# Two column forms of the expert matmuls: which goes first in each half of a weight pair, and in the down products

## The chip, the cores and the metric

The kernel runs on 1 core of one Trainium2 chip. The metric is the device time of one execution in microseconds (us): from the first to the last instruction of the program. Each kernel is run several times, and the median counts.

## The reference, cut to what matters

The program computes two transformer-like blocks over 256 tokens of 1024 features. The change lies in the last part of the second block, a mixture of experts: each token goes to two of eight experts, and an expert is a SwiGLU layer with 3584 hidden features.

```python
def _moe(h, w_router, w_gate, w_up, w_down):
    logits = jnp.einsum('td,de->te', xf, w_router, preferred_element_type=F32)
    top_logits, top_idx = lax.top_k(logits, TOP_K)
    gates = jax.nn.softmax(top_logits, axis=-1)
    ...
    hid = jax.nn.silu(lax.ragged_dot(xs, w_gate, group_sizes)) * lax.ragged_dot(xs, w_up, group_sizes)
    ys = lax.ragged_dot(hid, w_down, group_sizes)
    ys = ys * gates.reshape(-1)[order][:, None].astype(ys.dtype)
    out = jnp.zeros_like(xf).at[tok_sorted].add(ys)
```

All numbers are float32. The gates and the return to the tokens are not touched.

## The kernel before, in words

`experts_first` takes the first 96 tokens of each expert. For one expert the tokens are gathered and transposed into `xgT`, and then come up products (gate and up weights, 1024 to 3584) and down products (3584 to 1024). The weights of the eight experts come by DMA in pieces of 2 MB, 21 for one expert, into a ring of seven slots (`landed` waits for a piece, `give_back` returns a slot with the next matmul that ends).

The tokens are the stationary operand of TensorE and the weights stream by. Since 96 tokens fill only a part of the array's 128 columns, they are split in 64 and 32, and each part is computed in a form that puts several products beside each other in the array:

- the **wide form** (`pair_wide` L2796, `down_wide` L2853) has 64 tokens, in two column groups of 64: one takes the gate, the other the up weights (or two halves of the down weights), 512 columns each;
- the **narrow form** (`pair_narrow` L2812, `down_narrow` L2863) has 32 tokens, in four column groups of 32, 256 columns each.

A third shape of the array is the transpose of a finished hidden chunk (`turn_chunk` L2827, 128 by 128) and that of the next expert's tokens (`gather` L2756).

The 3584 hidden features are seven chunks of 512. Six of them go as three pairs (`pair`), and a pair has two halves, the first and the second 512 rows of its gate and up weights; sums run on in the accumulator banks from one half to the other. The seventh chunk goes alone, with one half. In the code before, a first half runs wide, then narrow, and a second half narrow, then wide; after the narrow products of a second half come the transposes of the pair before. The seventh chunk runs wide, then narrow. Behind it stand the transposes of chunks 5 and 6 (numbers 4 and 5), the next expert's `gather`, and the transpose of the seventh chunk itself (number 6). Then come the down products of the seven chunks: wide first for even chunks, narrow first for odd ones, so that two neighbours touch with the same form.

The order on every engine is the order of the program text; nothing is rearranged by a scheduler. TensorE's order is set by the loops of `pair` and `down`. ScalarE reads a finished gate sum and applies Silu (`silu_wide` L2894, `silu_narrow` L2900) and copies the transposed chunks out of the banks (`copy_turned` L2888). VectorE multiplies by the up sum (`times_wide` L2973, `times_narrow` L2980). After the last down product, ScalarE and VectorE copy the expert's rows into `ys`: first the wide bank behind the wait on `down64` (L2920, L3043), then the narrow one behind the wait on `down32` (L2923, L3046). Of the first seven experts `ys` leaves by DMA; the last expert's rows go back to the tokens by the matmuls of `scatter` (L2836), which wait for these copies.

One matmul of the program is two passes in the trace (float32), so the trace's counts are twice those of the instruction order.

Of the kernel before, what the change touches and what calls it, by code (L numbers as in the profile page):

```python
# [2637 lines left out]
NC = EF // BANK  # L2638
LOADS = 3 * NC
PAIRS = NC // 2  # L2640
# [31 lines left out]
def pair_slot(core, i):  # L2672
    return core.ring[:, slot_of(core, i), :].rearrange("p (k n) -> p k n", n=BANK if 4 * PAIRS <= i < 2 * NC else DM)


def experts_first(core, a, r, xn, gain):
# [36 lines left out]
    @core.block.sync  # L2713
    def _(sp):
        for n in range(SLOTS, NE * LOADS):
            e, i = n // LOADS, n % LOADS
            if i == SLOTS + 6 and e + 1 < NE:

                if e == 0:
                    sp.wait_ge(rows_spread, 16 * 2 * NT)  # L2720
                else:
                    sp.wait_ge(gathered, 2 * e + 2)
                sp.dma_start(taken[0:FIRST, :], core.expert_in[(e + 1) * FIRST:(e + 2) * FIRST, :])\
                  .then_inc(taken_in, 16)
            sp.wait_ge(core.weights_used, used0 + n - SLOTS + 1)
            sp.dma_start(pair_slot(core, i), pair_weight(a, e, i)).then_inc(core.landed[slot_of(core, i)], 16)

    @core.block.tensor
    def _(pe):
        def landed(e, i):  # L2730
            s = slot_of(core, i)
            pe.wait_ge(core.landed[s], landed0[s] + 16 * (3 * e + i // SLOTS))
# [32 lines left out]
        def pair(e, p):  # L2765


            chunks = range(2 * p, min(2 * p + 2, NC))
            halves = 2 if p < PAIRS else 1
            if p == 0:  # L2770
                pe.wait_ge(xg_ready, e + 1)
            for half in range(halves):
                i = 4 * p + 2 * half
                landed(e, i)
                landed(e, i + 1)
                w = [pair_slot(core, i), pair_slot(core, i + 1)]
                for form in (pair_wide, pair_narrow)[::-1 if half else 1]:
                    for c in chunks:
                        form(e, c, w, half, halves)
                    if half and form is pair_narrow and p:  # L2780
                        for c in range(2 * p - 2, 2 * p):
                            turn_chunk(e, c)
                pending[0] += 2
# [34 lines left out]
        def turn_chunk(e, c):  # L2818
            g = NC * e + c
            pe.wait_ge(hid64, g + 1)  # L2820
            pe.wait_ge(hid32, g + 1)
            if c >= 2:
                pe.wait_ge(hidT_ready, g - 1)
            elif e:
                pe.wait_ge(hidT_ready, g - 2 * c)
            for k in range(4):
                mm = pe.transpose(turn_out[c % 2][:, k * P:(k + 1) * P], hid[g % 4][:, k * P:(k + 1) * P], ident)  # L2827
                give_back(mm)
            mm.then_inc(turned, 1)
# [11 lines left out]
        def down(e, c):  # L2841
            pe.wait_ge(hidT_ready, NC * e + c + 1)
            landed(e, 2 * NC + c)
            w = pair_slot(core, 2 * NC + c)
            for form in (down_wide, down_narrow)[::1 if c % 2 == 0 else -1]:
                form(c, w)
            pending[0] += 1

# [34 lines left out]
    @core.block.scalar  # L2883
    def _(act):
        for e in range(NE):
            def copy_turned(c):
                act.wait_ge(turned, NC * e + c + 1)
                nc.scalar.copy(hidT[:, 4 * c:4 * c + 4, :], turn_out[c % 2][:, :].rearrange("p (k t) -> p k t", t=P))                      .then_inc(hidT_ready, 1)  # L2888

            def silu_wide(g):  # L2890
                act.wait_ge(gate64, g + 1)
                if g >= 2:
                    act.wait_ge(hid64, g - 1)
                nc.scalar.activation(sil[g % 2][upper, 0:BANK], wide_of(g % NC)[lower, :], ACT.Silu).then_inc(silu64, 1)  # L2894

            def silu_narrow(g):
                act.wait_ge(gate32, g + 1)
                if g >= 2:
                    act.wait_ge(hid32, g - 1)
                nc.scalar.activation(sil[g % 2][upper, BANK:BANK + 256], narrow_of(g % NC)[lower, :], ACT.Silu)\  # L2900
                  .then_inc(silu32, 1)

            for p in range(PAIRS):
                g = NC * e + 2 * p
                silu_narrow(g)
                silu_narrow(g + 1)
                if p:
                    copy_turned(2 * p - 2)
                    copy_turned(2 * p - 1)
                silu_wide(g)  # L2910
                silu_wide(g + 1)
            silu_wide(NC * e + NC - 1)
            silu_narrow(NC * e + NC - 1)
            copy_turned(NC - 3)
            copy_turned(NC - 2)
            copy_turned(NC - 1)
            act.wait_ge(down64, e + 1)
            if e:
                act.wait_ge(rows_written, 16 * e)
            nc.scalar.copy(ys[0:64, 0:BANK], y_wide[lower, :])  # L2920
            act.wait_ge(down32, e + 1)
            for q in range(2):
                last = nc.scalar.copy(ys[64:96, q * 256:(q + 1) * 256], y_narrow[quarter[q], 0:256])  # L2923
            last.then_inc(ys_by_scalar, 1)
# [26 lines left out]
    def _(dve):  # L2951
# [72 lines left out]
        for e in range(NE):  # L3024
            for p in range(PAIRS + 1):
                chunks = [NC * e + c for c in range(2 * p, min(2 * p + 2, NC))]
                for form in (times_narrow, times_wide)[::1 if p < PAIRS else -1]:
                    for g in chunks:
                        if g >= 4:
                            dve.wait_ge(turned, g - 3)  # L3030
                        form(g)
                if p == 1 and e + 2 == NE:
                    places(gated, r.gate, e + 1)
                if p and e == NE - 1:
                    add_fetched((p - 1) // 2, (p - 1) % 2)
                    if p == PAIRS:
                        add_fetched(1, 1)
            if e + 1 < NE:
                take_gathered(e + 1)
            dve.wait_ge(down64, e + 1)  # L3040
            if e:
                dve.wait_ge(rows_written, 16 * e)
            dve.tensor_copy(ys[0:64, BANK:DM], y_wide[upper, :])  # L3043
            dve.wait_ge(down32, e + 1)
            for q in range(2, 4):
                last = dve.tensor_copy(ys[64:96, q * 256:(q + 1) * 256], y_narrow[quarter[q], 0:256])  # L3046
            last.then_inc(ys_by_vector, 1)
# [412 lines left out]
```

## Time and profile before

| what | value |
|---|---|
| median of 3 runs | 1897.29 us (1896.97 to 1898.74) |
| the profiled execution: its own time | 1897.27 us |
| the profiled execution: span from first to last instruction | 1895.5 us |
| TensorE matmuls busy | 1837.6 us (97%) |
| VectorE, ScalarE, GpSimd busy | 413.7, 282.7, 95.2 us |
| moved from HBM | 482.82 MB, 262 GB/s over the span |
| experts, 960 to 1880 us: TensorE busy, granted clock, mean share of the 16 DMA engines | 918.92 of 920 us, 1.00, 0.98 |

The span is the time between the first and last recorded instruction; the execution's own time has some 1.8 us around it. The experts take the second half of the span. There TensorE and the DMA engines are both all but full, so the question of a change here is which of the two the others wait for, and what happens at the seams of TensorE's work.

### The profile page before, as it was taken

The page shows a single profiled execution, that of the slowest core. Times are in us where ns is not written, and L with a number is a line of the kernel's source. Part 1 is how long each engine was busy: PE and PEld are TensorE (multiplying, and loading weights), DVE is VectorE, ACT ScalarE, POOL GpSimd, SP SyncE. Part 2 cuts the span into 40 slices and gives each one's busy share as a digit, 9 for nine tenths or more (in the row PEclk, how much of TensorE's full clock was granted, in tenths as well). Part 3 has the DMA queues.
Part 4 walks back from the last instruction along what each step waited for, and adds up shares of the span by engine and source line. Part 5 has one row for each costly group of instructions (what it writes and reads, how often), then busy time and mean ns, then how long its engine had stood idle before and what let it go on. Part 6 is the DMA issues. An engine that isn't in the chain of part 4 may idle for free.

```text
span 1895.5 us, 28413 instructions
## 1 busy us (share of the span) xinstructions
PE 1837.6 (97%) x12772; PEld 918.2 (48%) x12772; DVE 413.7 (22%) x825; ACT 282.7 (15%) x569; POOL 95.2 (5%) x141
## 2 busy tenths in 40 slices
PE   7999999999999999999889999999999999999997
PEld 4576654456644454557544444443444434444443
DVE  3633323214510000236231010110101101011021
ACT  1200230223310000233201010110101101001011
POOL 0210000005100000024000000000000000000000
PEclk9999999999999999999989999999999999999999
DMA  9632217544224352532659999999999999999992
GB/s 338 211 131 90 85 61 242 176 169 144 79 89 177 122 189 84 179 134 89 233 195 390 407 384 409 390 388 393 386 407 376 398 389 389 407 373 406 395 404 92
DMA packets 169555, 492.87 MB, mean 260 GB/s; under 512 B 14587, under 2 KB 24076, under 8 KB 169173
## 3 DMA queue, kind: packets, MB, share of 16 engines
q1 hardware_dynamic: 161639, 472.52, 66.4%
q0 software_dynamic: 3632, 12.98, 1.9%
q10 hardware_dynamic: 4158, 5.49, 0.9%
q8 instruction: 103, 1.69, 0.4%
q14 instruction: 23, 0.19, 0.0%
HBM read 482.82 MB, written 13.00 MB: 262 GB/s over the span
## 4 chain that ended last, share of the span: by engine, by line
PE 91%; DMA 4%; DVE 3%; issue 1%; ACT 1%; POOL 0%; ACTq 0%; DVEq 0%; POOLq 0%; SPq 0%
PE bank L1262 32%; PE bank L2796 21%; PE bank L2812 10%; PE bank L2853 10%; PE bank L2863 5%; DMA shift_rows<-ring 2%; DMA ring<-shift_rows 1%; PE bank L2827 1%; PE bank L607 1%; PE bank L532 1%; PE bank L1274 1%; PE bank L1823 1%; PE bank L1809 1%; POOL work L515 0%; PE bank L2760 0%
## 5 line engine op out<-in xcount | busy, mean ns | idle before, releaser
L1262 PE MATMUL bank<-ring,work 128*128 128x512 f32 (+4 forms) x1632 | 673.1, 571 | 17.1 <-ACT work L1476 3.6
L1262 PEld LDWEIGHTS bank<-ring,work 128*128 128x128 f32 x1632 | 305.4, 191 | 355.3 <-issue 321.1
L2796 PE MATMUL bank<-ring,work 128*64 128x512 f32 x1792 | 391.6, 594 | 0.7 <-DVE work L2964 0.7
L2796 PEld LDWEIGHTS bank<-ring,work 128*64 128x64 f32 x1792 | 126.0, 137 | 247.1 <-issue 246.2
L2812 PE MATMUL bank<-ring,work 128*32 128x256 f32 x3584 | 200.0, 380 | 0.0
L2853 PE MATMUL bank<-ring,work 128*64 128x512 f32 x896 | 199.3, 596 | 0.0
L2812 PEld LDWEIGHTS bank<-ring,work 128*32 128x32 f32 x3584 | 113.5, 110 | 97.1 <-issue 25.9
L2853 PEld LDWEIGHTS bank<-ring,work 128*64 128x64 f32 x896 | 61.6, 137 | 120.8 <-issue 120.8
L2980 DVE TENSOR_TENSOR work<-work,bank 32x256 f32<-32x256 f32 x112 | 46.9, 419 | 334.4 <-ACT work L2900 321.1
L2863 PE MATMUL bank<-ring,work 128*32 128x256 f32 x1792 | 103.3, 381 | 0.0
L2863 PEld LDWEIGHTS bank<-ring,work 128*32 128x32 f32 x1792 | 55.1, 110 | 58.8 <-issue 25.9
L2973 DVE TENSOR_TENSOR work<-work,bank 64x512 f32<-64x512 f32 x56 | 38.7, 692 | 179.3 <-ACT work L2894 179.3
L2900 ACT ACTIVATE work<-bank 64x256 f32<-64x256 f32 x56 | 18.5, 370 | 351.6 <-PE bank L2812 351.6
L3043 DVE COPY work<-bank 64x512 f32<-64x512 f32 x8 | 5.5, 693 | 279.5 <-PE bank L2853 279.5
L2894 ACT ACTIVATE work<-bank 64x512 f32<-64x512 f32 x56 | 32.9, 588 | 187.8 <-PE bank L2796 187.8
L2920 ACT COPY work<-bank 64x512 f32<-64x512 f32 x8 | 4.6, 580 | 278.7 <-PE bank L2853 278.7
L2939 POOL DMA_DIRECT2D expert_rows<-work x7 | 3.6, 519 | 779.3 <-DVE work L3046 779.3
L2448 DVE SCALAR_TENSOR_TENSOR work<-bank,work 128x512 f32<-128x512 f32 (+1 forms) x12 | 8.5, 706 | 142.0 <-PE bank L1262 142.0
L532 PE MATMUL bank<-work,ring 128*128 128x256 f32 x128 | 30.6, 402 | 5.0 <-DVE ring L965 5.0
L1274 PEld LDWEIGHTS bank<-work 128*128 128x128 f32 x224 | 26.4, 141 | 13.7 <-issue 13.2
L2827 PE MATMUL bank<-work 128*128 128x128 f32 x224 | 31.1, 279 | 0.4 <-DVE work L2980 0.4
L2090 POOL TENSOR_TENSOR work<-work 128x512 f32<-128x512 f32 x4 | 5.1, 1270 | 524.1 <-ACT work L2034 524.1
(372 smaller groups left out, 1162.8 us busy)
## 6 DMA issues: line engine op xcount, KB each, us to landing
ring<-in_moe_w_gate SPq DMA_DIRECT2D x56, 2048.0 KB, 12.9
ring<-in_moe_w_up SPq DMA_DIRECT2D x56, 2048.0 KB, 10.6
ring<-in_moe_w_down SPq DMA_DIRECT2D x56, 2048.0 KB, 13.8
ring<-in_w_in SPq DMA_DIRECT2D x20, 2048.0 KB, 8.3
ring<-in_w_out SPq DMA_DIRECT2D x6, 2048.0 KB, 8.1
ring<-in_dense_w_gate SPq DMA_DIRECT2D x5, 2048.0 KB, 7.8
ring<-in_dense_w_up SPq DMA_DIRECT2D x5, 2048.0 KB, 7.8
ring<-in_dense_w_down SPq DMA_DIRECT2D x5, 2048.0 KB, 7.7
```

What stands on the lines that cost most here:

```text
L532: mm = pe.matmul(banks(j)[:, 0:SEQ], w[:, n, pair * P:(pair + 1) * P], uT[:, n, :], start=(n == 0), stop=(n == KD - 1))
L607: mm = pe.matmul(banks(j)[own, head(h)], left[own, tt, h, :], right[own, tt, h, :], start=True, stop=True)
L1262: mm = pe.matmul(banks(j)[:, 0:width], x[:, k0 + kt, tt * P:(tt + 1) * P], w[:, kt, c0:c0 + width], start=first and n == 0, stop=last and ...
L1274: mm = pe.transpose(core.banks(j)[:, n * P:(n + 1) * P], src[:, tt, k * P:(k + 1) * P], core.ident)
L2796: mm = pe.matmul(out[rows, :], xgT[:, half * tiles + k, 0:64], w[n][:, k, cols], start=(half == 0 and k == 0), stop=last)
L2812: mm = pe.matmul(out[quarter[q], :], xgT[:, half * tiles + k, 64:96], w[q // 2][:, k, cols], start=(half == 0 and k == 0 and c % 2 == 0), ...
L2827: mm = pe.transpose(turn_out[c % 2][:, k * P:(k + 1) * P], hid[g % 4][:, k * P:(k + 1) * P], ident)
L2853: mm = pe.matmul(y_wide[half, :], hidT[:, 4 * c + k, 64:128], w[:, k, n * BANK:(n + 1) * BANK], start=first, stop=last)
L2863: mm = pe.matmul(y_narrow[quarter[q], 0:256], hidT[:, 4 * c + k, 0:32], w[:, k, q * 256:(q + 1) * 256], start=first, stop=last)
L2894: nc.scalar.activation(sil[g % 2][upper, 0:BANK], wide_of(g % NC)[lower, :], ACT.Silu).then_inc(silu64, 1)
L2973: dve.tensor_tensor(hid[g % 4][upper, :], sil[g % 2][upper, 0:BANK], wide_of(g % NC)[upper, :], ALU.mult)\
L2980: last = dve.tensor_tensor(hid[g % 4][0:32, (q - 2) * 256:(q - 1) * 256], sil[g % 2][quarter[q], BANK:BANK + 256], narrow_of(g % NC)[quart ...
```

## The change

The order of the two forms is turned round everywhere in the experts. A first half now runs narrow, then wide, and a second half wide, then narrow. The seventh chunk runs narrow, then wide, and the down products narrow first for even chunks and wide first for odd ones. ScalarE and VectorE take the finished sums in the new order. The transposes of the pair before still stand behind the narrow products of the second half, which are now the last of the pair. No instruction is added or taken away, and no wait; the copies into `ys` keep their order (wide bank first).

```diff
@@ pair (TensorE)
-                for form in (pair_wide, pair_narrow)[::-1 if half else 1]:
+                for form in (pair_narrow, pair_wide)[::-1 if half else 1]:
                     for c in chunks:
                         form(e, c, w, half, halves)
                     if half and form is pair_narrow and p:
@@ down (TensorE)
-            for form in (down_wide, down_narrow)[::1 if c % 2 == 0 else -1]:
+            for form in (down_wide, down_narrow)[::-1 if c % 2 == 0 else 1]:
                 form(c, w)
@@ experts_first (ScalarE)
             for p in range(PAIRS):
                 g = NC * e + 2 * p
+                silu_wide(g)
+                silu_wide(g + 1)
                 silu_narrow(g)
                 silu_narrow(g + 1)
                 if p:
                     copy_turned(2 * p - 2)
                     copy_turned(2 * p - 1)
-                silu_wide(g)
-                silu_wide(g + 1)
+            silu_narrow(NC * e + NC - 1)
             silu_wide(NC * e + NC - 1)
-            silu_narrow(NC * e + NC - 1)
@@ experts_first (VectorE)
-                for form in (times_narrow, times_wide)[::1 if p < PAIRS else -1]:
+                for form in (times_wide, times_narrow)[::1 if p < PAIRS else -1]:
```

TensorE's instructions of the up products of the second expert, in the order before (L2796 wide, L2812 narrow, L2827 transposes; a row is a run of equal instructions):

```order
L2796 MATMUL bank<-ring,work 64x512 x16
L2812 MATMUL bank<-ring,work 32x256 x64
L2796 MATMUL bank<-ring,work 64x512 x32
L2812 MATMUL bank<-ring,work 32x256 x64
L2827 MATMUL bank<-work 128x128 x8
L2796 MATMUL bank<-ring,work 64x512 x32
L2812 MATMUL bank<-ring,work 32x256 x64
L2827 MATMUL bank<-work 128x128 x8
L2796 MATMUL bank<-ring,work 64x512 x32
L2812 MATMUL bank<-ring,work 32x256 x32
L2827 MATMUL bank<-work 128x128 x8
```

The same place in the order after:

```order
L2812 MATMUL bank<-ring,work 32x256 x32
L2796 MATMUL bank<-ring,work 64x512 x32
L2812 MATMUL bank<-ring,work 32x256 x64
L2796 MATMUL bank<-ring,work 64x512 x32
L2812 MATMUL bank<-ring,work 32x256 x32
L2827 MATMUL bank<-work 128x128 x8
L2812 MATMUL bank<-ring,work 32x256 x32
L2796 MATMUL bank<-ring,work 64x512 x32
L2812 MATMUL bank<-ring,work 32x256 x32
L2827 MATMUL bank<-work 128x128 x8
L2812 MATMUL bank<-ring,work 32x256 x32
L2796 MATMUL bank<-ring,work 64x512 x16
```

The wide products lie in four runs in both orders, the narrow ones in four runs before and in six after, and the transposes now have narrow products on both sides, except behind the seventh chunk, where wide products come ahead of them.

TensorE at the end of the last expert, its last down products and the `scatter` matmuls, before:

```order
L2863 MATMUL bank<-ring,work 32x256 x32
L2853 MATMUL bank<-ring,work 64x512 x16
L2863 MATMUL bank<-ring,work 32x256 x32
L2853 MATMUL bank<-ring,work 64x512 x16
L2863 MATMUL bank<-ring,work 32x256 x16
L2836 MATMUL bank<-work 128x512 x4
```

And after:

```order
L2853 MATMUL bank<-ring,work 64x512 x16
L2863 MATMUL bank<-ring,work 32x256 x32
L2853 MATMUL bank<-ring,work 64x512 x16
L2863 MATMUL bank<-ring,work 32x256 x32
L2853 MATMUL bank<-ring,work 64x512 x8
L2836 MATMUL bank<-work 128x512 x4
```

The last product of an expert was narrow and is now wide; the down products lie in four wide and four narrow runs in both orders.

## Rows read from the trace of the kernel before

**Rows 1.** The page, part 4: shares of the chain of work that ended last.
```profile
PE 91%; DMA 4%; DVE 3%; issue 1%; ACT 1%; POOL 0%; ACTq 0%; DVEq 0%; POOLq 0%; SPq 0%
```
**Rows 2.** Busy time by stretch, 960 to 1880 us; columns as in its first line.
```profile
core 0: us, PE busy (x) PEld busy (x) DVE busy (x) ACT busy (x) POOL busy (x), PEclk, DMA share, GB/s
960.00:1880.00 920.00, 918.92 (x8345) 385.90 (x8347) 115.54 (x240) 91.52 (x190) 11.45 (x15) 1.00 0.98 379
```
**Rows 3.** TensorE's waits inside the experts: us in total, times, longest us.
```profile
PE bank L2796 <- DVE work L2964: 0.7, 1, 0.7
...
PE bank L2827 <- DVE work L2980: 0.4, 1, 0.4
```
**Rows 4.** Timeline of TensorE, merged by runs: start us, us, engine, line, shapes, passes.
```profile
1104.62 7.11 PE L2812 MATMUL bank<-ring,work 128*32 128x256 f32 x128
1111.66 1.09 PE L2827 MATMUL bank<-work 128*128 128x128 f32 x8
1112.68 13.95 PE L2796 MATMUL bank<-ring,work 128*64 128x512 f32 x64
1126.57 7.12 PE L2812 MATMUL bank<-ring,work 128*32 128x256 f32 x128
...
1148.52 3.66 PE L2812 MATMUL bank<-ring,work 128*32 128x256 f32 x64
1152.11 1.09 PE L2827 MATMUL bank<-work 128*128 128x128 f32 x8
...
1153.70 0.60 PE L2827 MATMUL bank<-work 128*128 128x128 f32 x4
1154.23 3.65 PE L2853 MATMUL bank<-ring,work 128*64 128x512 f32 x16
1157.82 3.66 PE L2863 MATMUL bank<-ring,work 128*32 128x256 f32 x64
1161.41 7.09 PE L2853 MATMUL bank<-ring,work 128*64 128x512 f32 x32
1168.43 3.66 PE L2863 MATMUL bank<-ring,work 128*32 128x256 f32 x64
...
1226.50 1.09 PE L2827 MATMUL bank<-work 128*128 128x128 f32 x8
```
**Rows 5.** L2726, the loads of the expert weights: from issue to landing.
```profile
DMA to landing us min/median/max: 7.6/12.4/18.8
```
**Rows 6.** The narrow line: duration of one in ns, min/median/max, weight loads and matmuls.
```profile
L2812 PEld LDWEIGHTS bank<-ring,work x3584: 105/110/111, 968.8 to 1840.8; 128*32 128x32 f32 x200
L2812 PE MATMUL bank<-ring,work x3584: 378/379/404, 968.8 to 1841.1; 128*32 128x256 f32 x200
```
**Rows 7.** Timeline of the end of the last expert; in brackets the idle time before.
```profile
1878.85 1.93 PE L2863 MATMUL bank<-ring,work 128*32 128x256 f32 x32
...
1879.02 0.69 DVE L3043 COPY work<-bank 64x512 f32<-64x512 f32 x1 [33.60 <-PE bank L2853]
...
1880.85 0.86 DVE L3046 COPY work<-bank 32x256 f32<-32x256 f32 x2 [1.14 <-PE bank L2863]
...
1881.77 3.71 PE L2836 MATMUL bank<-work 96*128 96x512 f32 x8 [0.99 <-DVE work L3046]
```
**Rows 8.** Timeline behind the seventh chunk of rows 4: ScalarE and VectorE.
```profile
1152.21 0.38 ACT L2900 ACTIVATE work<-bank 64x256 f32<-64x256 f32 x1 [3.01 <-PE bank L2812]
...
1152.68 0.85 DVE L2980 TENSOR_TENSOR work<-work,bank 32x256 f32<-32x256 f32 x2 [2.69 <-ACT work L2900]
```
**Rows 9.** The page, part 5: the wide form's multiply and Silu; busy us, mean ns.
```profile
L2973 DVE TENSOR_TENSOR work<-work,bank 64x512 f32<-64x512 f32 x56 | 38.7, 692 | 179.3 <-ACT work L2894 179.3
...
L2894 ACT ACTIVATE work<-bank 64x512 f32<-64x512 f32 x56 | 32.9, 588 | 187.8 <-PE bank L2796 187.8
```
**Rows 10.** Timeline behind the seventh chunk of the last expert: TensorE and VectorE.
```profile
1841.36 1.09 PE L2827 MATMUL bank<-work 128*128 128x128 f32 x8
...
1841.93 0.85 DVE L2980 TENSOR_TENSOR work<-work,bank 32x256 f32<-32x256 f32 x2 [2.58 <-ACT work L2900]
...
1842.88 0.30 PE L2827 MATMUL bank<-work 128*128 128x128 f32 x1 [0.42 <-DVE work L2980]
```

## The prediction, made before the run

> **What bounds the kernel now.** I read the chain of work that ended last first: TensorE holds 91% of it [rows 1]. In the stretch of the experts TensorE is busy 918.92 of 920 us at a granted clock of 1.00 (the 2.4 GHz level), and the DMA engines are busy 0.98 of it [rows 2]. Two units are full, so the list of TensorE's waits has to say which one leads. It shows two waits in the whole stretch, 0.7 us at its start and 0.4 us behind a transpose, both on VectorE [rows 3]. None is on a weight load.
>
> How much room the loads have can be estimated. From one expert's transposes to the same place in the next are 1226.50 - 1111.66 = 114.84 us [rows 4], for 21 loads: 5.47 us a load, so a slot of the ring of seven comes round in 38.3 us. A half pair uses it for some 10.5 us (a wide run of 7.02 and a narrow one of 3.5 [rows 4]), and the slowest load took 18.8 us from issue to landing [rows 5]. About 9 us are left. So TensorE leads: every us that its sequence grows or shrinks in the experts is one of the kernel, and a growth gives the loads more room.
>
> The other thing to see is in the timeline of TensorE's runs [rows 4]: what a run costs beyond its passes. A narrow run of 128 passes takes 1111.66 - 1104.62 = 7.04 us until the next run starts; one of 64 takes 1152.11 - 1148.52 = 3.59. Two of 64 take 7.18, so cutting one run in two costs 0.14 us. For the wide form, 64 passes take 1126.57 - 1112.68 = 13.89 and 32 take 1168.43 - 1161.41 = 7.02, so a cut costs 0.15 us. The 0.14 is there whether transposes follow (1148.52) or wide products do (1157.82 to 1161.41, also 3.59). Part of it is the first pass, which runs 404 ns where the usual is 379 [rows 6]; the rest is the gap until the next form may start.
>
> **The change, part by part.**
>
> *Runs of TensorE.* The change adds no instruction. Per expert the passes lie like this before: wide 32, 64, 64, 64; narrow 128, 128, 128, 64; down products wide 16, 32, 32, 32 and narrow 64, 64, 64, 32. After: wide 64, 64, 64, 32; narrow 64, 128, 64, 64, 64, 64; down products narrow 32, 64, 64, 64 and wide 32, 32, 32, 16. The wide runs stay eight, the narrow ones become ten from eight. The reason is where the transposes stand: before, they lay between narrow and wide products, at a seam that was there anyway. Now narrow products stand on both sides of them, so they cut two narrow runs that would join (second pair's end with third pair's start, third pair's end with the seventh chunk). Cost: 2 cuts x 8 experts x 0.14 us = 2.24 us, all of it on the path, since nothing but TensorE's own order stands around it. That the kernel's very last run is wide instead of narrow moves this by 0.01 us only (0.15 for 0.14), and such a run of eight products takes as long to its end: a narrow one lasts 1.93 us [rows 7], a wide run of 8 passes comes to 3.65 - 8 x 0.215 = 1.93 us (0.215 us a pass from the runs of 64 and 32 [rows 4]).
>
> TensorE's mode change is also a subject of the Trainium skill: TensorEngine Tiling (Array Packing), Key Properties, says that a switch of the tiling mode drains the engine, and TensorE: Matmul & The Clock Gate, Step-by-step: what each phase is for, puts a drain at about 128 cycles. At 2.4 GHz that would be an estimated 0.053 us a cut, so 0.85 us in place of 2.24, and a sum of 1.6 us; the rows show 0.14, and I go by the rows.
>
> *Seams that before does not have.* Two kinds are new: transposes followed by narrow products (three per expert, 24 in all), and wide products followed by transposes (one per expert). For the second, the nearest row is the wide run's own surplus of 0.15; a narrow run costs the same in front of transposes as in front of wide products, so I take 0 more, with 0.05 x 8 = 0.4 us either way. For the first, the lowest bound is that the two extra narrow runs of an expert, both of which stand right behind transposes, start for free: then the 2.24 fall away. The highest is that their four weight loads, 0.11 us each [rows 6], go one after the other instead of side by side: 0.33 us x 24 = 7.9 us. I take the row of a narrow run, 0.14, since behind wide products and in front of either follower it does not vary; the ends go into the range by their chances.
>
> *The seventh chunk.* Transposes 4 and 5 and the next tokens' gather follow it, and then transpose 6, which needs the seventh chunk's own Silu and product. Let S be the start of transpose 4. TensorE itself gets to transpose 6 at S + 1.59 (1153.70 - 1152.11 [rows 4]). Before, narrow came last: Silu starts at S + 0.10, the product ends at S + 1.42 [rows 8]. After, wide comes last: 0.10, Silu 0.588, hand-over 0.09 (from the end of Silu to 1152.68 [rows 8]), product 0.692 [rows 9]: S + 1.47. From the product's end to the transpose are 0.10 us (1842.88 less 1842.78 [rows 10]), so S + 1.57, and 0.02 us of cover are left. I take 0; if the hand-overs are 0.05 longer it is 0.03 x 7 = 0.2 us. In the last expert no gather stands between, TensorE waits already (S + 1.52 [rows 10]), and it becomes S + 1.57: +0.05 us.
>
> *The end of the last expert.* Before, the wide bank was copied (0.69 us on VectorE) while the narrow products ran, and behind them only the 0.86 us of narrow copies stood before `scatter` [rows 7]. After, the wide products are last. VectorE and ScalarE both wait on `down64` first, with the narrow copies queued behind, so the wide copy falls behind the last product as well: +0.69 us, on the path. For the first seven experts the same delay hits only the DMA of the rows and, 10 us later, the next expert's first use of these banks, which covers it.
>
> *The rest* costs nothing. Slots are given back at the same points of TensorE's sequence, give or take one pass, and the loads have the 9 us. In the pairs, Silu, products and copies are some 2 to 3 us behind a run, and who needs them is a run of 3.5 us or more later.
>
> Sum: 2.24 + 0.05 + 0.69 = 2.98 us. The profiled execution took 1897.27 us, the median is 1897.29, so the sum goes on either alike: **1900.3 us**, 0.16% slower.
>
> A measurement of this kernel can tell about 0.2% from no change, 3.8 us, so the line lies at 1901.1; the forecast counts as within it, with 0.8 us to spare.
>
> **The rivals.**
>
> *A dear seam (slower).* If a narrow run behind transposes starts later than one behind wide products, every expert pays three times. It decides from 0.8 / 24 = 0.034 us a seam. With a third of the bound (0.11 us, one weight load more in the open) it gives 2.6 us more, 1902.9 us; the whole bound gives 1908.2. For it: this seam is in no row. Against it: the first pass of a narrow run never shows more than 404 ns [rows 6], and loads of the four column groups lie beside other work everywhere else.
>
> *A free seam (no loss).* Transposes followed by narrow products might cost nothing of the 0.14, because the four small loads of the next run slip in beside the transposes. Then only 0.74 remain: 1898.0 us. Against it: transposes followed by wide products show a gap too; a run of 8 takes 1.02 us to the next, one of 4 takes 0.53 [rows 4], twice 0.53 being more than 1.02.
>
> *The seventh chunk waits.* If Silu and product of the wide form start later than S + 0.10, TensorE waits at transpose 6 in every expert; 0.1 us late gives 0.08 x 7 = 0.6 us more, 1900.9 us.
>
> *The order helps where no row shows it,* such as a better spacing of slot returns and loads. With no wait on a load there is nothing to win but noise: 1897 us or less.
>
> **How the numbers follow.** The forecast has 0.70, of which 0.07 lie above 1901.1 by the spread of runs (1896.97 to 1898.74 before). The dear seam has 0.12, all slower. The free seam has 0.08, the seventh chunk 0.07 (0.02 of it slower), the unseen help 0.03, half of it faster by the whole 3.8 us, rounded up to 0.02. So slower 0.07 + 0.12 + 0.02 = 0.21, faster 0.02, within 0.77. The range reaches down to the free seam, 1898.0, and up to a seam dearer by 0.09 us (24 x 0.09 = 2.2), 1902.5.
>
> **What would show it.** In the timeline after, narrow runs of 64 passes behind transposes should take 3.59 us to the next run; the stretch from one expert's transposes to the next expert's should be 114.84 + 0.28 = 115.12 us; transpose 6 should have no idle time before it in seven experts; TensorE should wait about 1.7 us before `scatter` instead of 0.99. The prediction is wrong if the runs behind transposes are longer or shorter than 3.59, if TensorE waits for a load anywhere, or if the loss lies outside the experts.

## The result, and the profile after

The changed kernel takes 1902.24 us (median of 10 runs, 1898.24 to 1903.59) against 1897.46 us of the kernel before (10 runs, 1894.32 to 1899.29): ratio 1.0022, 95% interval 1.0013 to 1.0032. A second set gave 1900.41 us (12 runs) against 1897.54 us, ratio 1.0018 (1.0008 to 1.0028). The forecast was 1900.3 us, a ratio of 1.0016, in a range of 1898.0 to 1902.5. Both intervals lie above 1, so the change is a loss, of some 0.2%. (A ratio is estimated from all runs of its set and is not the quotient of the two medians.)

The page of the changed kernel, its span and its first line of busy us (share of the span, instructions):

```profile
span 1898.5 us, 28413 instructions
...
PE 1841.1 (97%) x12772; PEld 916.2 (48%) x12772; DVE 413.6 (22%) x825; ACT 282.7 (15%) x569; POOL 96.3 (5%) x141
```

The profiled execution took 1900.3 us, 3.0 more than that of before, and the forecast sum was 2.98. That these two agree is luck: as the parts below show, a term that was missed and an earlier start of the experts cancel.

One expert in TensorE's timeline of the changed kernel, to be held against [rows 4]:

```profile
1092.71 7.11 PE L2812 MATMUL bank<-ring,work 128*32 128x256 f32 x128
1099.76 13.95 PE L2796 MATMUL bank<-ring,work 128*64 128x512 f32 x64
1113.64 3.66 PE L2812 MATMUL bank<-ring,work 128*32 128x256 f32 x64
1117.23 1.09 PE L2827 MATMUL bank<-work 128*128 128x128 f32 x8
1118.25 3.66 PE L2812 MATMUL bank<-ring,work 128*32 128x256 f32 x64
1121.85 13.95 PE L2796 MATMUL bank<-ring,work 128*64 128x512 f32 x64
...
1143.93 7.09 PE L2796 MATMUL bank<-ring,work 128*64 128x512 f32 x32
1150.95 1.10 PE L2827 MATMUL bank<-work 128*128 128x128 f32 x8
...
1152.55 0.60 PE L2827 MATMUL bank<-work 128*128 128x128 f32 x4
...
1232.35 1.09 PE L2827 MATMUL bank<-work 128*128 128x128 f32 x8
```

The narrow run of 64 behind transposes takes 1121.85 - 1118.25 = 3.60 us to the next run, like every other of its length (3.59 in front of transposes, 1113.64 to 1117.23). The transposes take 1.02 us, as before. The wide run in front of transposes takes 7.02, as it did in front of narrow products. From one expert's transposes to the next's are 115.12 us, where [rows 4] have 114.84: the two cuts, 0.28 us.

The ends of the experts, first the kernel before (its first weight product; the last one is in [rows 7]):

```profile
961.83 1.08 PE L2796 MATMUL bank<-ring,work 128*64 128x512 f32 x4 [0.65 <-DVE work L2964]
```

then the changed kernel (first weight product, last down products, scatter):

```profile
960.12 1.07 PE L2812 MATMUL bank<-ring,work 128*32 128x256 f32 x16 [0.65 <-DVE work L2964]
...
1877.65 3.65 PE L2853 MATMUL bank<-ring,work 128*64 128x512 f32 x16
1883.03 5.40 PE L2836 MATMUL bank<-work 96*128 96x512 f32 x8 [1.73 <-DVE work L3046]
```

The experts, from the first weight product to the end of the last one, take 1881.30 - 960.12 = 921.18 us; before, 1880.78 - 961.83 = 918.95. That is +2.23. The pause before scatter is 1.73 us instead of 0.99, +0.74. VectorE's copies show why: the wide one now stands behind the last product, in front of the narrow ones.

```profile
1881.41 0.69 DVE L3043 COPY work<-bank 64x512 f32<-64x512 f32 x1 [35.45 <-PE bank L2853]
1882.12 0.86 DVE L3046 COPY work<-bank 32x256 f32<-32x256 f32 x2
```

And scatter takes 5.40 us instead of 3.71 [rows 7], with the same eight passes: +1.69, which was not in the sum. The busy time by stretch of the changed kernel (the columns are in its first line) has the granted clock there, last but two:

```profile
core 0: us, PE busy (x) PEld busy (x) DVE busy (x) ACT busy (x) POOL busy (x), PEclk, DMA share, GB/s
1883.00:1884.20 1.20, 1.17 (x3) 0.68 (x4) 0.00 (x0) 1.18 (x2) 0.00 (x0) 1.00 0.00 0
1884.20:1888.40 4.20, 4.20 (x6) 1.35 (x4) 1.28 (x2) 1.25 (x3) 0.00 (x0) 0.59 0.03 10
1884.50:1887.50 3.00, 3.00 (x5) 1.30 (x4) 1.28 (x2) 0.38 (x1) 0.00 (x0) 0.50 0.02 5
```

Some 1.2 us into scatter, behind the longer pause, the granted clock falls to 0.50 (the 1.2 GHz level); the 0.59 of the longer stretch takes in the rise at its end. Against these +4.7 us stands a part that has nothing to do with the change: all that comes before the experts. The experts' gather starts at 954.14 us in the profile of before and at 952.47 us here, -1.67. Over all the profiles below, that same point, with the same code ahead of it, lies anywhere between 952.33 and 958.17 us. So two single executions can't be compared by their totals, while the stretch of the experts repeats: it is 921.18 us in both profiles of the changed kernel.

### The profile page after: what moved, and what is told of

Its sections match the earlier page's. It is cut to its first block, busy times and chain, and to the rows that moved or that the text cites. A ratio compares the mean times of both kernels' runs of the same rounds, so it can differ in the third digit from the quotient of the medians.

```text
span 1898.5 us, 28413 instructions
## 1 busy us (share of the span) xinstructions
PE 1841.1 (97%) x12772; PEld 916.2 (48%) x12772; DVE 413.6 (22%) x825; ACT 282.7 (15%) x569; POOL 96.3 (5%) x141
## 3 DMA queue, kind: packets, MB, share of 16 engines
q8 instruction: 103, 1.69, 0.4%
## 4 chain that ended last, share of the span: by engine, by line
PE 91%; DMA 4%; DVE 3%; issue 1%; ACT 1%; POOL 0%; SPq 0%; ACTq 0%; DVEq 0%; POOLq 0%
PE bank L1262 32%; PE bank L2796 21%; PE bank L2812 11%; PE bank L2853 10%; PE bank L2863 5%; DMA shift_rows<-ring 2%; DMA ring<-shift_rows 1%; PE bank L2827 1%; PE bank L607 1%; PE bank L532 1%; PE bank L1274 1%; PE bank L1823 1%; PE bank L1809 1%; DMA work<-in_mu_shift 1%; POOL work L515 0%
## 5 line engine op out<-in xcount | busy, mean ns | idle before, releaser
L2796 PE MATMUL bank<-ring,work 128*64 128x512 f32 x1792 | 391.6, 594 | 0.0
L2796 PEld LDWEIGHTS bank<-ring,work 128*64 128x64 f32 x1792 | 125.9, 137 | 250.7 <-issue 250.7
L2812 PE MATMUL bank<-ring,work 128*32 128x256 f32 x3584 | 203.3, 380 | 0.7 <-DVE work L2964 0.7
L2812 PEld LDWEIGHTS bank<-ring,work 128*32 128x32 f32 x3584 | 111.6, 110 | 97.3 <-issue 27.8
L2827 PE MATMUL bank<-work 128*128 128x128 f32 x224 | 31.1, 279 | 0.4 <-DVE work L2973 0.4
```

What stands on the lines that cost most here:

```text
L2796: mm = pe.matmul(out[rows, :], xgT[:, half * tiles + k, 0:64], w[n][:, k, cols], start=(half == 0 and k == 0), stop=last)
L2812: mm = pe.matmul(out[quarter[q], :], xgT[:, half * tiles + k, 64:96], w[q // 2][:, k, cols], start=(half == 0 and k == 0 and c % 2 == 0), ...
```

## The experiments

The questions were three: whether the cut runs, and nothing else about the new order, cost the 2.2 us; what the end costs; and whether the pause brings the clock down. Then, if a run costs 0.14 us wherever it stands, joining runs must give time back.

**The changed kernel once more** (no edit).

> The changed kernel once more, unedited, for a second profile and more timed runs. Theory A2 (formed on the profiles so far): experts 921.2 us from their first weight product to the end of the last one (before 918.95), pause of 1.73 us before scatter in every execution; scatter takes 3.71 us in most executions and 5.4 us in some, because the clock falls only where the pause lies badly. Rival D: the clock falls in scatter of this kernel every time. Ratio to before: A2 1.0016 to 1.0022, D 1.0025.

Measured: 1900.41 us, ratio 1.0018 (1.0008 to 1.0028). Its last down products and scatter:

```profile
1881.32 3.65 PE L2853 MATMUL bank<-ring,work 128*64 128x512 f32 x16
1886.70 3.71 PE L2836 MATMUL bank<-work 96*128 96x512 f32 x8 [1.73 <-DVE work L3046]
```

The pause is 1.73 us again, and scatter takes 3.71. So the clock doesn't fall there every time, and rival D (it falls in every execution) is out. The experts take 921.18 us, as in the first profile.

**The transposes at a seam.**

```diff
@@ pair, from the changed kernel
-                    if half and form is pair_narrow and p:
+                    if half and form is pair_wide and p:
                         for c in range(2 * p - 2, 2 * p):
                             turn_chunk(e, c)
@@ experts_first (ScalarE)
                 silu_wide(g)
                 silu_wide(g + 1)
-                silu_narrow(g)
-                silu_narrow(g + 1)
                 if p:
                     copy_turned(2 * p - 2)
                     copy_turned(2 * p - 1)
+                silu_narrow(g)
+                silu_narrow(g + 1)
```

> The changed order, but with the transposes of the pair before moved from behind the second half's narrow products to the seam between its wide and narrow ones (ScalarE's copies moved likewise), so that they cut no narrow run: eight narrow runs per expert again. Theory A (a run costs 0.14 us beyond its passes, whatever stands around it): 16 x 0.14 = 2.24 us less than the changed kernel, one expert's transposes to the next's 114.84 us again, narrow runs of 128 passes 7.04 us; the end of the last expert stays as in the changed kernel, so some 1900.0 us and 1.0013 of before. Rival B (the loss belongs to the new order of the forms itself, by waits or by slot returns, not to the cut runs): no change against the changed kernel, some 1902 us.

Measured: 1897.88 us, ratio 1.0005 (0.9993 to 1.0016). TensorE's timeline:

```profile
1112.38 1.09 PE L2827 MATMUL bank<-work 128*128 128x128 f32 x8
1113.40 7.11 PE L2812 MATMUL bank<-ring,work 128*32 128x256 f32 x128
1120.45 13.95 PE L2796 MATMUL bank<-ring,work 128*64 128x512 f32 x64
1134.33 1.10 PE L2827 MATMUL bank<-work 128*128 128x128 f32 x8
1135.36 7.11 PE L2812 MATMUL bank<-ring,work 128*32 128x256 f32 x128
...
1227.22 1.09 PE L2827 MATMUL bank<-work 128*128 128x128 f32 x8
...
1879.87 3.71 PE L2836 MATMUL bank<-work 96*128 96x512 f32 x8 [1.73 <-DVE work L3046]
```

The narrow runs are joined to 128 again, 7.05 us from transposes to wide products, and an expert takes 114.84 us. The experts together take 919.01 us in this profile, 2.17 less than the changed kernel. Rival B falls: with the same order of the forms, and only the place of the transposes different, the loss inside the experts is gone. The pause is 1.73 us and scatter 3.71 here. The median is 2.1 us under the 1900.0 expected, which had been worked out from the first median of the changed kernel, 1902.24; the interval reaches to 1.0016 and so doesn't exclude the 1.0013 expected. The finding rests on the stretch of the experts, not on the totals.

**The end alone.**

```diff
@@ down, from the kernel before
-            for form in (down_wide, down_narrow)[::1 if c % 2 == 0 else -1]:
+            for form in (down_wide, down_narrow)[::1 if c % 2 == 0 and (e, c) != (NE - 1, NC - 1) else -1]:
```

> The kernel before, with one edit: the very last down product (chunk seven of the last expert) runs narrow, then wide. It is the changed kernel's end alone. Theory A: the wide copy moves behind the last product (+0.69 us), TensorE waits 1.7 us instead of 0.99 before scatter, and that longer pause lets the granted clock fall during scatter, which then takes 5.4 us instead of 3.7: +2.4 us, 1899.9 us. Rival C (the lower clock in scatter of the changed kernel's profile has nothing to do with the pause, and comes and goes by itself): +0.7 us, 1898.2 us, scatter 3.7 us as often as before.

Measured: 1898.99 us (11 runs) beside 1897.31, ratio 1.0003 (0.9992 to 1.0015). Scatter in its profile:

```profile
1884.23 3.71 PE L2836 MATMUL bank<-work 96*128 96x512 f32 x8 [1.73 <-DVE work L3046]
```

The 0.74 us of pause is shown. The longer scatter that theory A asked for is not there in this profile. The ratio doesn't decide: 2.4 us would be 1.0013, inside its interval. The edit is also not quite the changed kernel's end alone, since it cuts one more run: the last two down products now go narrow, wide, narrow, wide where they went narrow, wide, narrow, and the experts take 919.10 us, 0.15 more than before, the price of one wide run.

**The pause filled**, in the changed kernel and in the one before.

```diff
@@ experts_first (TensorE), from the changed kernel
+        pe.matmul(narrow_out[0][:, 0:512], hidT[:, 0, :], hid[0][:, 0:512], start=True, stop=True)
+        pe.matmul(narrow_out[0][:, 0:256], hidT[:, 0, :], hid[0][:, 0:256], start=True, stop=True)
         scatter(NE - 1, 0, turn_out)
```

The kernel before got two products of 256 columns.

> The changed kernel, with two extra matmuls into an unused bank (768 columns, some 1.3 us, results not used) between the last down product and scatter, so that TensorE's pause there shrinks from 1.73 to some 0.4 us; scatter itself can start no earlier. Theory A (the pause lets the clock fall): granted clock 1.00 through scatter, scatter 3.7 us instead of 5.4, 1.7 us less than the changed kernel, some 1900.5 us. Rival C: scatter's time and the total do not change, some 1902 us.

> The kernel before, with two extra matmuls into an unused bank (512 columns, some 0.86 us) in its pause of 0.99 us before scatter. Theory A: its scatter already runs at the full clock (3.71 us in the profile), so nothing is to be had: 1897.3 us, within 0.3 us of before. Rival C (the clock falls there by itself in a part of the executions, in this kernel too): up to 1.7 us less on the median, and a narrower spread.

Measured: 1901.27 us and 1.0016 (1.0006 to 1.0027) for the changed kernel, 1896.88 us and 0.9996 (0.9985 to 1.0007) for the one before. Scatter takes 3.71 us in both profiles. The intervals are wider than the 1.7 us in dispute, so by their times these two tell nothing. Nor do the profiles decide, since scatter also takes 3.71 us in other profiles with the full pause.

**Longer pauses.** The kernel before with five or eight more ScalarE copies behind the wide one, in the last expert; one execution of each.

```diff
@@ experts_first (ScalarE), from the kernel before; five copies, the eight go on likewise
+            if e == NE - 1:
+                for t in [*hid, taken[:, 0:BANK], taken[:, BANK:DM]][0:5]:
+                    nc.scalar.copy(t[0:64, :], y_wide[lower, :])
             act.wait_ge(down32, e + 1)
```

> The kernel before, with five extra ScalarE copies (0.58 us each, into tiles no longer used) ahead of its narrow copies in the last expert: the pause before scatter grows from 0.99 to some 2.5 us. Theory A2 (the pause can let the clock fall, more surely the longer it is): scatter at the half clock in part, 4.5 to 7 us instead of 3.71. Rival C (the fall has nothing to do with the pause): scatter 3.71 us.

> The same with eight extra copies: a pause of some 4.2 us. Theory A2: scatter at the half clock in part or whole, 4.5 to 7.2 us instead of 3.71. Rival C: scatter 3.71 us.

Scatter with five more copies:

```profile
1881.03 3.68 PE L2836 MATMUL bank<-work 96*128 96x512 f32 x8 [2.07 <-ACT work L2926]
```

and with eight:

```profile
1884.04 5.37 PE L2836 MATMUL bank<-work 96*128 96x512 f32 x8 [3.51 <-ACT work L2928]
```

The pauses came out shorter than estimated (2.07 and 3.51 us for 2.5 and 4.2). With 2.07 us scatter kept its 3.7 us, as rival C had it and not theory A2; with 3.51 it took 5.37, at a mean granted clock of 0.68 over 1883.60 to 1889.00. One execution of each doesn't settle whether the pause is the cause; the pauses of the joined kernel below add to it.

**The copies the other way round.**

```diff
@@ experts_first (VectorE; ScalarE likewise), from the changed kernel
-            dve.wait_ge(down64, e + 1)
+            dve.wait_ge(down32, e + 1)
             if e:
                 dve.wait_ge(rows_written, 16 * e)
-            dve.tensor_copy(ys[0:64, BANK:DM], y_wide[upper, :])
-            dve.wait_ge(down32, e + 1)
             for q in range(2, 4):
-                last = dve.tensor_copy(ys[64:96, q * 256:(q + 1) * 256], y_narrow[quarter[q], 0:256])
-            last.then_inc(ys_by_vector, 1)
+                dve.tensor_copy(ys[64:96, q * 256:(q + 1) * 256], y_narrow[quarter[q], 0:256])
+            dve.wait_ge(down64, e + 1)
+            dve.tensor_copy(ys[0:64, BANK:DM], y_wide[upper, :]).then_inc(ys_by_vector, 1)
```

> The changed kernel, with the copies into ys in the other order: ScalarE and VectorE wait for down32 first and copy the narrow bank while the wide products still run, and the wide bank behind down64. Theory A: only the one wide copy (0.69 us on VectorE) stands behind the last product, so the pause before scatter is 0.87 us instead of 1.73, and the total 0.86 us less than the changed kernel; the experts stay at 921.2 us. Rival: the hand-overs, not the copies, set the pause, and it stays above 1.2 us.

Measured: 1899.49 us, ratio 1.0003 (0.9993 to 1.0012). VectorE at the end of the last expert:

```profile
1879.75 0.86 DVE L3043 COPY work<-bank 32x256 f32<-32x256 f32 x2 [31.89 <-PE bank L2863]
1883.26 0.69 DVE L3045 COPY work<-bank 64x512 f32<-64x512 f32 x1 [2.65 <-PE bank L2853]
```

The narrow copies are done while wide products still run, and the pause is 0.80 us, less than before's 0.99. So the whole +0.74 us of the end came from the order in which the two engines wait, and it was to be had back without touching TensorE. The experts stay at 921.19 us.

**The down products joined**, from the kernel before, with these copies.

```diff
@@ in place of down
+            for c, form in ([(c, down_wide) for c in (0, 1)] + [(c, down_narrow) for c in (0, 1, 2, 3)]
+                            + [(c, down_wide) for c in (2, 3, 4, 5)] + [(c, down_narrow) for c in (4, 5, 6)]
+                            + [(6, down_wide)]):
+                first = (form is down_wide) == (c in (0, 1, 4, 5))
+                if first:
+                    pe.wait_ge(hidT_ready, NC * e + c + 1)
+                    landed(e, 2 * NC + c)
+                form(c, pair_slot(core, 2 * NC + c))
+                if not first:
+                    pending[0] += 1
```

> The kernel before, with its down products regrouped: wide for chunks 0 and 1, narrow for 0 to 3, wide for 2 to 5, narrow for 4 to 6, wide for 6, which joins the next expert's first wide run; and the copies into ys narrow first. No product is added or left out. Theory A (every run costs 0.15 us wide, 0.14 us narrow): 15 wide and 16 narrow runs fewer, 15 x 0.15 + 16 x 0.14 = 4.5 us less in the experts (918.95 to 914.5), 0.1 us less in the pause: 1892.7 us, 0.9976 of before. Rival E (the run's cost is not general, or the longer hold of the slots makes TensorE wait for loads): less than half of that gain, or waits on loads in TensorE's list.

Measured: 1893.0 us (9 runs), ratio 0.9969 (0.9955 to 0.9982): some 0.3% faster than the kernel before. TensorE's down products of one expert and the end:

```profile
1155.24 7.09 PE L2858 MATMUL bank<-ring,work 128*64 128x512 f32 x32
1162.26 7.11 PE L2868 MATMUL bank<-ring,work 128*32 128x256 f32 x128
1169.30 13.95 PE L2858 MATMUL bank<-ring,work 128*64 128x512 f32 x64
1183.19 5.39 PE L2868 MATMUL bank<-ring,work 128*32 128x256 f32 x96
1188.51 3.65 PE L2858 MATMUL bank<-ring,work 128*64 128x512 f32 x16
1191.99 7.04 PE L2796 MATMUL bank<-ring,work 128*64 128x512 f32 x32
...
1878.70 3.71 PE L2836 MATMUL bank<-work 96*128 96x512 f32 x8 [0.80 <-DVE work L3049]
```

From the first down product of the expert to the next expert's first product are 36.75 us (1155.24 to 1191.99); before, the same stretch took 37.28 us (1154.23 [rows 4] to 1191.51). The experts take 914.49 us, 4.46 less than before, for 4.5 expected. TensorE's list of waits has none on a load of the experts.

**The pairs joined as well.**

```diff
@@ pair, in place of the loop over halves
+            for second, form in enumerate((pair_wide, pair_narrow)[::-1 if p % 2 else 1]):
+                for half in range(halves):
+                    if not second:
+                        landed(e, 4 * p + 2 * half)
+                        landed(e, 4 * p + 2 * half + 1)
+                    for c in chunks:
+                        form(e, c, w[half], half, halves)
+                    if second:
+                        pending[0] += 2
+                if not second and 0 < p < PAIRS:
+                    for c in range(2 * p - 2, 2 * p):
+                        turn_chunk(e, c)
```

ScalarE and VectorE take the sums in the same order.

> The regrouped down products, and the pairs likewise: one form runs through both halves of a pair before the other (wide first for the pairs 0 and 2, narrow first for pair 1 and the seventh chunk), the transposes between the two forms. Theory A: 23 wide and 32 narrow runs fewer than before, 23 x 0.15 + 32 x 0.14 = 7.9 us less in the experts (918.95 to 911.0), if no load comes late: 1889.3 us, 0.9958 of before. A half pair's slots are held some 7 us longer, against some 9 us of room, so TensorE may wait for loads at the tightest places. Rival E: it waits for loads in every pair, the gain is below 4 us.

Measured: 1917.75 us, ratio 1.0104 (1.0089 to 1.012): a loss of 1% where a gain was expected. TensorE's list of waits (us in total, times, longest), then one of the places:

```profile
PE bank L2813 <- DMA ring<-in_moe_w_up: 18.7, 8, 4.7
```

```profile
1091.80 10.57 PE L2813 MATMUL bank<-ring,work 128*32 128x256 f32 x192
1104.81 5.28 PE L2813 MATMUL bank<-ring,work 128*32 128x256 f32 x64 [2.45 <-DMA ring<-in_moe_w_up]
```

Once in each expert the second half of pair 1 waits for its up weights, whose slot pair 0 gave back only after both forms of its first half. The issue of this load in the kernel before:

```profile
1087.79 0.37 SPq L2726 DMA_DIRECT2D ring<-in_moe_w_up  x1
```

and here:

```profile
1095.90 0.37 SPq L2726 DMA_DIRECT2D ring<-in_moe_w_up  x1
```

Joining takes time from the load at both ends. It is issued some 7 us later in the expert, since the slot is held longer, and it is wanted some 7 us sooner, since the narrow products of pair 1's second half now stand right behind those of its first. In the kernel before, 20.3 us lie between its issue and its use (1087.79 to 1108.1); here 6.5 are left (to 1102.36, where the wait begins). The quickest load of the kernel before took 7.6 us [rows 5].

The waits also cost more than their length: the 64 passes behind this one take 5.21 us to the next run (1104.81 to 1110.02), not 3.59. The granted clock by stretch, behind four of the eight waits:

```profile
1104.00:1110.00 6.00, 5.19 (x64) 2.74 (x64) 0.00 (x0) 0.00 (x0) 0.00 (x0) 0.72 1.02 412
1223.00:1229.00 6.00, 6.00 (x71) 3.99 (x72) 0.19 (x1) 0.65 (x2) 0.00 (x0) 0.72 1.03 413
1571.00:1578.00 7.00, 6.16 (x72) 4.11 (x72) 0.00 (x0) 0.76 (x3) 0.00 (x0) 0.76 1.02 411
1806.00:1816.00 10.00, 6.99 (x70) 3.89 (x71) 0.05 (x1) 0.52 (x2) 0.94 (x1) 0.66 1.02 414
```

The experts take 939.28 us, 28.2 over the 911.05 that the runs alone would give. Three parts make it up. The waits themselves are 18.7. Behind these four the 64 passes take 5.21, 5.28, 5.27 and 6.37 us instead of 3.59: 7.8 us by the lower clock. And each wait cuts a run in two, which costs some 0.2 us beyond the idle time, 1.6 for the eight. An expert whose clock stayed up shows the last: with a wait of 1.55 us its 256 narrow passes take 15.71 us to the next run (976.20 to 991.91), where an uncut run would take 10.50 for 192 and 3.46 for the other 64, or 13.96. Together 28.1.

The eight pauses also bear on the clock. Behind those of 1.17, 1.34 and 1.55 us the 64 passes kept their 3.59 us; of four between 2.45 and 2.54 us three brought the clock down (2.48 did not); 4.69 us did. In the twelve other profiles the granted clock is 1.00 over 965 to 1870 us, most of the stretch of the experts. Over all profiles, the six falls from 965 us to the end of scatter all stand right behind a pause of TensorE, so rival C (the fall has nothing to do with the pause) doesn't fit.

**Joined where the slots allow it.** Pair 0 keeps its halves apart (narrow, wide, wide, narrow), pairs 1 and 2 are joined, and the down products begin and end narrow (the joined order with the two forms exchanged).

```diff
@@ pair, ahead of the loop over the forms of all_joined
+            if p == 0:
+                for half in range(2):
+                    landed(e, 2 * half)
+                    landed(e, 2 * half + 1)
+                    for form in (pair_narrow, pair_wide)[::-1 if half else 1]:
+                        for c in chunks:
+                            form(e, c, w[half], half, halves)
+                    pending[0] += 2
+                return
```

> All products of the kernel, runs joined where the slots allow it: pair 0 narrow, wide, wide, narrow by halves as in the changed kernel; pair 1 narrow, then wide through both halves; pair 2 wide, then narrow; chunk seven narrow, wide; transposes between two forms; down products narrow 0 and 1, wide 0 to 3, narrow 2 to 5, wide 4 to 6, narrow 6, which joins the next expert's first narrow run. Copies into ys as before. The one load that came late in all_joined (the second half of pair 1, whose slot pair 0 held through both forms) now has pair 0's slot back after 10.4 us. Theory A: 24 wide and 23 narrow runs fewer than before, 24 x 0.15 + 23 x 0.14 = 6.8 us less in the experts (918.95 to 912.1), no wait on a load: 1890.7 us, 0.9964 of before. Rival E: another load comes late, TensorE's list shows waits on DMA in the experts, and the gain is under that of downs_joined (4.5 us).

Measured: 1894.58 us (12 runs) beside 1896.91, ratio 0.9983 (0.9972 to 0.9994). TensorE's timeline, the two places where it waits for a load in the experts:

```profile
1327.22 3.66 PE L2822 MATMUL bank<-ring,work 128*32 128x256 f32 x64 [1.13 <-DMA ring<-in_moe_w_up]
...
1785.42 3.66 PE L2822 MATMUL bank<-ring,work 128*32 128x256 f32 x64 [1.87 <-DMA ring<-in_moe_w_up]
```

The experts take 915.63 us, 3.3 less than before where 6.8 was expected. The two waits are 3.0 of the missing 3.5. Each also cuts a run of 192 narrow passes, which takes 10.50 us where it is whole: with the wait of 1.13 us it takes 11.83 (1318.98 to 1330.81), 0.2 more than run and wait, so the two come to 3.4. Rival E holds here: a load is late, that of pair 1's second half again, in two experts, and the gain is less than that of the down products alone. Its issue ahead of the first of these waits:

```profile
1313.06 0.37 SPq L2726 DMA_DIRECT2D ring<-in_moe_w_up  x1
```

From there to its use are 13.0 us (to 1326.09): with pair 0's slot back early, the load is still wanted sooner than in the kernel before.

## Why the prediction was right, point by point

**TensorE leads, not the loads.** Right for this change: no wait on a load appears in the experts, and the growth came through one to one. The estimate of some 9 us of room is not borne out as a figure: it is a mean over the ring, while a load's room hangs on when its slot comes back and when it is wanted. In all_joined one load lost some 14 us of the 20.3 from issue to use, half of it by the longer hold and half by the earlier use, and TensorE waited in every expert.

**The cut runs, 2.24 us.** Measured 2.23 between the two profiles, 2.17 when only the transposes' place is undone. That a run's cost is general is shown by joining: 31 runs fewer gave 4.46 us, 0.144 each.

A switch of tiling mode drains the engine, by the Trainium skill (TensorEngine Tiling (Array Packing), Key Properties). A fixed cost at each change of form fits that, though no row shows the drain itself. The 128 cycles that the Trainium skill gives for a drain (TensorE: Matmul & The Clock Gate, Step-by-step: what each phase is for), an estimated 0.053 us at 2.4 GHz, don't fit: the measured 0.14 decides. The Trainium skill has some 0.175 us around a lone bf16 matmul beyond its columns (TensorE: Matmul & The Clock Gate, Single matmul latency), which is nearer to the rows.

**The seams not seen before.** Taken at nothing extra, and so it was: 3.60 us behind transposes, 7.02 for a wide run in front of them. Both the dear seam and the free seam are out.

**The seventh chunk.** In seven experts no wait was expected, with 0.02 us of cover: transpose 6 starts 1152.55 - 1150.95 = 1.60 us after transpose 4, without idle time. In the last expert +0.05 was expected; TensorE's wait there is 0.43 us instead of 0.42 [rows 10], so +0.01. The sum came out 0.04 us long, mostly at the hand-over from the product to the transpose.

**The end, 0.69 us.** Measured 0.74: the wide copy's 0.69, and 0.05 of slightly longer hand-overs.

**What was missed: the clock behind the pause.** The sum left scatter at its 3.71 us. In one of the two profiles of the changed kernel it took 5.40. Three kernels of this study with the same end and the same 1.73 us (after_again, turns_at_seam, last_wide) kept 3.71. So the term is 1.69 us in a part of the executions, one of four seen; a quarter would be an estimated 0.4 us on the mean. The step that failed is "The end of the last expert": it priced the longer pause as its length only. How often the clock falls there isn't settled by four profiles.

**The median.** The forecast lies 1.9 us under the first median and 0.1 us under the second; the ratios 1.0022 and 1.0018 hold 1.0016 within their intervals. The first set lies 4.8 us above its kernel before and the second 2.9, with the same code; no trace shows what made the first set longer, so that the second came this close to the forecast is partly luck. In the profiles a good part of the scatter arises ahead of the experts, whose gather starts at 952.33 to 958.17 us. The 3.0 us between the two profiled executions are -1.67 of that, +2.23, +0.74, +1.69 and +0.02 of small rests, so a match of totals would have hidden a term that was missing.

## What to carry to other kernels

Where TensorE alternates between forms of different column groups, count the runs, not the instructions: each change of form costs a fixed 0.14 to 0.15 us here, and work of a third form belongs at a seam that is there anyway, not inside a run. Joining runs pays until a load comes late, because a buffer is held longer or the next one is wanted sooner. Then a wait costs more than itself: it cuts a run, and the clock can fall behind it. Where two engines wait for two results, let them wait for the earlier one first, and look at the order again when the results change places.

## What the runs showed of the hardware that was not expected

A pause of TensorE in an otherwise full stretch can bring the granted clock to half for some us behind it, with no difference in the code: 1.73 us did so in one of four profiles, 1.87 and 2.07 us did not, 2.45 to 2.54 us did so in three of four places, 3.51 and 4.69 us in the one place each; pauses of 0.79 to 1.55 us never did. The Trainium skill (TensorE: Matmul & The Clock Gate, HAM oscillation — how this bites in real kernels) says that idle gaps that are long enough bring the lower clock. The rows here add that between 1.73 and 2.54 us the length of the pause alone doesn't decide; what else does is open.
